# Order of w_out against two query pairs, and key-score buffers, in a one-layer encoder step with product-key experts

**Profile.** How to read it: one execution, slowest core, us unless ns; L and a number is a source line. 1 busy time by engine, 2 the same in 40 slices (tenths; PEclk the granted TensorE clock), 3 DMA queues, 4 the chain that set the end, 5 groups by cost and what they waited for, 6 DMA issues and landing times.

```text
span 2630.6 us, 29221 instructions
## 1 busy us (share of the span) xinstructions
PE 2321.7 (88%) x11802; PEld 1684.9 (64%) x11802; DVE 1470.8 (56%) x2342; ACT 376.1 (14%) x657; POOL 678.1 (26%) x470
## 2 busy tenths in 40 slices
PE   8999999988964698888697799899999999999980
PEld 8999999947621588777697799544444444444430
DVE  3333333254588978677564470355555555555578
ACT  3444333321000211000031140000000000000001
POOL 2000000000154623222101100234334444444452
PEclk9999999998987699999898999999999999999995
DMA  6444444465999899999958948899999999999994
GB/s 248 145 147 146 144 146 146 154 255 209 422 397 364 325 400 396 420 421 416 421 202 336 420 163 306 339 418 418 418 419 414 421 417 415 420 417 421 413 396 202
DMA packets 129924, 861.41 MB, mean 327 GB/s; under 512 B 14752, under 2 KB 14880, under 8 KB 33824
## 3 DMA queue, kind: packets, MB, share of 16 engines
q1 hardware_dynamic: 63360, 425.88, 41.3%
q0 software_dynamic: 56960, 408.97, 37.8%
q10 hardware_dynamic: 9504, 25.17, 2.5%
HBM read 833.75 MB, written 26.21 MB: 327 GB/s over the span
## 4 chain that ended last, share of the span: by engine, by line
DMA 44%; PE 32%; DVE 13%; issue 6%; POOL 4%; ACT 2%; DVEq 0%; ACTq 0%; SPq 0%; POOLq 0%
DMA scratch<-peer_v,idx_v 26%; DMA arena<-peer_u,idx_u 13%; PE bank L1243 8%; DVE scratch L1635 5%; PE bank L963 4%; PE bank L964 3%; PE bank L967 3%; DMA ln_rows<-u_tiles 3%; POOL arena L574 2%; PE bank L1085 2%; PE bank L1226 2%; PE bank L985 2%; PE bank L981 2%; PE bank L982 2%; DVE arena L1574 1%
## 5 line engine op out<-in xcount | busy, mean ns | idle before, releaser
L1574 DVE CUSTOM_DVE_ANT_0 arena<-arena,x 128x2048 f32<-128x2048 f32 x256 | 583.4, 2287 | 206.7 <-DMA arena<-peer_u,idx_u 206.5
L574 POOL DMA_INDIRECT arena<-peer_u,idx_u x256 | 333.6, 1303 | 625.4 <-DVE dots L1574 575.6
L1635 DVE SCALAR_TENSOR_TENSOR scratch<-scratch,gate 128x2048 f32<-128x2048 f32 x112 | 263.3, 2351 | 383.5 <-DMA scratch<-peer_v,idx_v 382.7
L589 POOL DMA_INDIRECT scratch<-peer_v,idx_v x112 | 272.2, 2430 | 465.9 <-DVE scratch L1635 454.8
L1243 PE MATMUL bank<-scratch,ln_rows 128*128 128x128 f32 x2048 | 244.3, 279 | 50.0 <-DMA ln_rows<-u_tiles 35.2
L1243 PE MATMUL bank<-scratch,cache 128*128 128x128 f32 x2048 | 243.3, 278 | 48.4 <-DMA cache<-u_tiles 48.4
L1243 PEld LDWEIGHTS bank<-scratch,ln_rows 128*128 128x128 f32 x2048 | 236.7, 195 | 55.9 <-DMA ln_rows<-u_tiles 40.9
L1243 PEld LDWEIGHTS bank<-scratch,cache 128*128 128x128 f32 x2048 | 235.8, 194 | 53.9 <-DMA cache<-u_tiles 53.9
L1286 DVE TENSOR_TENSOR arena_rounded<-arena,w_high 128x1024 fp32r<-128x1024 f32 x96 | 114.3, 1229 | 266.7 <-ACT w_high L656 266.7
L1263 PE MATMUL bank<-ln_rows,scratch 128*128 128x512 f32 x512 | 232.7, 597 | 9.9 <-DVE arena L1609 9.9
L1263 PE MATMUL bank<-cache,arena 128*128 128x512 f32 x512 | 230.2, 592 | 0.0
(11 more groups left out here) (209 smaller groups left out, 2852.2 us busy)
## 6 DMA issues: line engine op xcount, KB each, us to landing
ln_rows<-u_tiles SPq DMA_DIRECT2D x64, 1024.0 KB
cache<-u_tiles SPq DMA_DIRECT2D x64, 1024.0 KB
ln_rows<-peer_v SPq DMA_DIRECT2D x64, 1024.0 KB
cache<-peer_v SPq DMA_DIRECT2D x64, 1024.0 KB
arena<-w_heads SPq DMA_DIRECT2D x32, 1024.0 KB, 5.0
arena<-w_out SPq DMA_DIRECT2D x24, 1024.0 KB, 7.7
arena<-w_heads SPq DMA_DIRECT2D x8, 2048.0 KB, 8.6
arena<-w_q SPq DMA_DIRECT2D x16, 1024.0 KB, 9.5
```

The costliest lines, as they stand in the source:

```text
L574: pool.indirect_dma_start(out=u_row[k % U_SLOTS], out_offset=None, in_=peer_u, in_offset=bass.IndirectOffsetOnAxis(ap=idx_u[:, p % 2, k:k ...
L589: pool.indirect_dma_start(out=v_row[slot], out_offset=None, in_=peer_v, in_offset=bass.IndirectOffsetOnAxis(ap=idx_v[:, q % 2, k:k + 1], a ...
L1574: dve.tensor_tensor_reduce(u_row[slot], u_row[slot], x1[:, 0 if p < H else 2, :], 1.0, 0.0, ALU.mult, ALU.add, dots[:, p % 2, k:k + 1]).th ...
L1635: dve.scalar_tensor_tensor(out=residual2, in0=v_row[slot], scalar=coef[:, GROUPS_DENSE + q, k:k + 1], in1=residual2, op0=ALU.mult, op1=ALU ...
```

**Old kernel.**

| What | Value |
| --- | --- |
| time, median of 3 runs | 2635.32 us (2633.76 to 2635.41) |
| the profiled execution's own time, and its span | 2632.29 us, 2630.6 us |
| busy share: PE, PEld, DVE, ACT, POOL | 88%, 64%, 56%, 14%, 26% |
| HBM traffic | 861.41 MB moved, mean 327 GB/s |
| chain that ended last, by engine | DMA 44%, PE 32%, DVE 13%, issue 6% |
| gathers of u, L574 on POOL | x256, idle before 625.4 us, of which 575.6 us for the dots of L1574 |
| dots, L1574 on DVE | 583.4 us busy, mean 2287 ns; idle before 206.7 us, almost all for the gathered rows |

**Computes.**

```python
x = layer_norm(alpha * x + mixed @ w_out, ln1_g, ln1_b)       # mixed: both attention halves
q = (x @ w_q).reshape(n, 8, 2, 128)                           # 8 heads, two halves
s = einsum('nhcd,hckd->nhck', q, subkeys)                     # 128 key scores for each half
s1, i1 = top_k(s[:, :, 0], 16); s2, i2 = top_k(s[:, :, 1], 16)
top, pos = top_k(s1[..., None] + s2[..., None, :], 16)        # 16 experts for each head
g = softmax(top)
act = gelu(einsum('nd,nhkd->nhk', x, u_tab[eidx])) * g        # u_tab, v_tab: 16384 rows of 2048
x = layer_norm(alpha * x + einsum('nhk,nhkd->nd', act, v_tab[eidx]), ln2_g, ln2_b)
```

**Change tried.** TensorE projects only the first two query pairs of block 0, then w_out for blocks 1 and 2, then the last two pairs of block 0, whose weights now come through the ring. Block 0's key scores of pairs 0 and 3 keep the old buffer; pairs 1 and 2 have buffers of their own in the space of block 0's attention output. ScalarE copies pairs 2 and 3 after the first two heads' gelu, around LayerNorm 1 of blocks 1 and 2. On VectorE the choice of the third pair goes from head 2's dots, ahead of LayerNorm 1 of blocks 1 and 2, to behind it, among half of head 3's dots.

```diff
-        key_scores = [[cache[:, 3, :]...] * 4, [flat[:, 3 * ROW + j * 1024:...] for j in range(4)]]
+        after = [flat[:, 3 * ROW + j * 1024:3 * ROW + (j + 1) * 1024]... for j in range(6)]
+        old_keys = cache[:, 3, :].rearrange("p (c l k) -> p c l k", c=2, l=LANES)
+        key_scores = [[old_keys, after[0], after[1], old_keys], after[2:6]]
 # SyncE
-            with sp.Fori(1, 4) as j:
-                for i in range(4):
-                    sp.wait_ge(query_done[0], (j - 1) * 4 + i + 1)
-                    sp.dma_start(wq_slot[i], w_q[j * 4 + i]).then_inc(wq_loaded[i], 16)
+            for i in range(4):
+                sp.wait_ge(query_done[0], i + 1)
+                sp.dma_start(wq_slot[i], w_q[4 + i]).then_inc(wq_loaded[i], 16)
             for i in range(16):
                 if i < RING:
-                    sp.wait_ge(query_done[0], 3 * 4 + i + 1)
+                    sp.wait_ge(query_done[0], 4 + i + 1)
                 else:
                     sp.wait_ge(wo_used[1], i - RING + 1)
                 sp.dma_start(wq_slot[i % RING], w_out[i]).then_inc(ring_loaded[i % RING], 16)
+            for i in range(8):
+                if i < RING:
+                    sp.wait_ge(wo_used[1], 16 - RING + i + 1)
+                else:
+                    sp.wait_ge(query_done[0], 8 + i - RING + 1)
+                sp.dma_start(wq_slot[i % RING], w_q[8 + i]).then_inc(ring_loaded[i % RING], 16)
             for i in range(16):
                 if i < RING:
-                    sp.wait_ge(wo_used[1], 16 - RING + i + 1)
+                    sp.wait_ge(query_done[0], 16 - RING + i + 1)
...
 # ScalarE
-                if grp == 0:
-                    act.wait_ge(half_read[grp], j + LEAD)
+                if grp == 0 and j == 3:
+                    act.wait_ge(half_read[grp], 1 + LEAD)
...
             copies(0)
             copies(1)
             gate_numerators(0, 0)
-            copies(2)
-            for i in range(2):
-                copy_query(0, 3, i)
             gate_numerators(0, 1)
...
             activate(0)
             activate(1)
-            for i in range(2):
-                copy_keys(0, 3, i)
-            gate_numerators(0, 2)
-            activate(2)
+            copies(2)
             ln1_deviation(1)
+            copies(3)
             ln1_scale(1)
             copy_x1T(1)
...
+            activate(2)
+            gate_numerators(0, 2)
             activate(3)
 # TensorE
-            with pe.Fori(0, 4) as j:
+            with pe.Fori(0, 2) as j:
...
                 project_out(1, g, wq_slot[i % RING], out_banks(n))
+            for j in range(2, 4):
+                for i in range(2):
+                    for c in range(2):
+                        m = 16 + (j - 2) * 4 + 2 * i + c
+                        pe.wait_ge(ring_loaded[m % RING], m // RING * 16 + 16)
+                        project_query(0, j, i, c, wq_slot[m % RING])
+                for i in range(2):
+                    score_keys(0, j, i)
...
 # VectorE
-            dots_and_choice(2, 0, 2)
+            dots_of(2, 0, 7)
             add_residual(1, 2, out_banks(2), 3 * 4)
+            dots_of(2, 7, 10)
             add_residual(1, 3, out_banks(3), 4 * 4)
             ln1_moments(1)
-            dots_of(3, 0, 2)
+            dots_of(2, 10, 12)
             ln1_shift(1)
-            dots_of(3, 2, 6)
+            dots_of(2, 12, 14)
             ln1_affine(1, 0)
-            dots_of(3, 6, 10)
+            dots_of(2, 14, 16)
             ln1_affine(1, 1)
-            dots_of(3, 10, 16)
+            dots_and_choice(3, 0, 2, K // 2)
+            dots_of(3, K // 2, K)
             dots_and_choice(4, 0, 3)
```

More of the change, by code:

```diff
@@ L148, in build @@
         queryT = cache[:, 2, :].rearrange("p (a n) -> p a n", a=2)
-        key_scores = [[cache[:, 3, :].rearrange("p (c l k) -> p c l k", c=2, l=LANES)] * 4,
-                      [flat[:, 3 * ROW + j * 1024:3 * ROW + (j + 1) * 1024]
-                       .rearrange("p (c l k) -> p c l k", c=2, l=LANES) for j in range(4)]]
+        after = [flat[:, 3 * ROW + j * 1024:3 * ROW + (j + 1) * 1024].rearrange("p (c l k) -> p c l k", c=2, l=LANES)
+                 for j in range(6)]
+        old_keys = cache[:, 3, :].rearrange("p (c l k) -> p c l k", c=2, l=LANES)
+        key_scores = [[old_keys, after[0], after[1], old_keys], after[2:6]]
         scratch = sb("scratch", [P, 9728])
@@ L1180, in _ @@
             for i in range(2):
-                pe.wait_ge(query_copied[0][i], 4 + LEAD)
+                pe.wait_ge(query_copied[0][i], 2 + LEAD)
             pe.wait_ge(diff_normed, 6)
@@ L1197, in _ @@
                         m = j * 4 + 2 * i + c
-                        pe.wait_ge(ring_loaded[m % RING], ((16 + m) // RING) * 16 + 16)
+                        pe.wait_ge(ring_loaded[m % RING], (24 + m) // RING * 16 + 16)
                         project_query(1, j, i, c, wq_slot[m % RING])
@@ L1588, in dots_of, with dots_and_choice @@
                     dot(p * K + k)
-            def dots_and_choice(p, grp, j):
+            def dots_and_choice(p, grp, j, dots=K):
                 at = [0]
                 def rows(every=False):
-                    if at[0] < K:
-                        upto = K if every else min(at[0] + 2, K)
+                    if at[0] < dots:
+                        upto = dots if every else min(at[0] + 2, dots)
                         dots_of(p, at[0], upto)
```

**Outcome.** The edit cost 0.93% of the run time.

The kernel after the change takes 2659.79 us (median of 7 runs, 2657.2 to 2660.82); the kernel before 2635.36 us (8 runs). The ratio is 1.0093, 95% interval 1.0082 to 1.0104: slower by about 24 us, outside the range forecast. The profiled execution has a span of 2656.4 us against 2630.6 us.

The account below looks back on a forecast made before the run. DMA engines and the chain of gathers were taken to bound the kernel from about 640 to 1305 us. Of 13.0 + 4.4 = 17.4 us idle DMA, half was taken back, leaving about 8 us won: 2627 us, range 2611 to 2645.

Parts of the forecast that it names:

- TensorE is not the limit, the DMA engines and the chain of gathers are: From about 640 to 1305 us DMA engines and the chain of gathers bound the kernel; TensorE waits 23.03 and 53.66 us.
- The bytes are the same, and what can be won or lost is idle DMA: From about 640 to 1305 us the change removes no work and moves the same bytes; only idle DMA can be won.
- 17.4 us of idle DMA are there to be won, and half of it is kept: Idle DMA of 0.26 of 50 us and 0.11 of 40 us, 13.0 + 4.4 us; half taken back, about 8 us won.
- the 13.0 us: The larger part of the 17.4 us of idle DMA to be won: 0.26 of 50 us.
- The half that is taken back: TensorE waits longer for the first residual and for ScalarE between tile groups, leaving DMA partly idle: half of 17.4 us lost.
- The tiles of u come 40 us earlier: Queries of blocks 1 and 2 and the u tiles come about 40 us earlier, most of that off the path.
- The 48 dots instead of 58: VectorE reaches LayerNorm 1 of blocks 1 and 2 with 48 dots done instead of 58.
- The tiles may not run past the gather chain: The tiles of u may not pass tile 60 before the chain of gathers gets there.
- The way to end slower: GpSimd stands at the fifth head's indices copy; three late gathers, 10 us of empty chain and longer waits give 2645 us.
- The later stages carry the difference to the end: After the gather stretch, later stages carry the gain of about 8 us to the end unchanged.

**Why the prediction was wrong.**

The prediction was 2627 us, faster by 8; the change made the kernel slower by 24 us (2635.4 to 2659.8, ratio 1.0093, interval 1.0082 to 1.0104).

The main cause, shown by a run: in ScalarE's program the scale of LayerNorm 1 for blocks 1 and 2 now stands behind the copy of block 0's last query pair, and that pair waits for weights that load beside the gathers. VectorE, which does the dots of the gathered rows, stands 12.05 us for the scale, and GpSimd issues no gather for 18.72 us. With only the scale put ahead of that copy the kernel took 2646.1 us, so this order costs 10 us by the ratios (1.0093 to 1.0053) or 14 us by the medians, of the 24. It leaves a rest of 9 to 14 us whose cause is not shown.

Step by step:

- *TensorE is not the limit, the DMA engines and the chain of gathers are.* Held. After the change TensorE meets a new wait of 37.69 us, because ScalarE copies the first queries of blocks 1 and 2 only after the gelu of a head whose dots are late. With three of these query pairs copied before the gelus, and the scale ahead as well, that wait shrank to 12.96 us and the tiles of u came 17 us earlier than with the scale ahead alone, but the time went only from 2646.1 to 2644.8 us, with overlapping intervals; without the scale ahead it went from 2659.8 to 2653.8 us, with intervals that overlap too. So moving this wait is worth 6 us at most by the medians. TensorE's waiting as a whole was not taken away: it came back between the groups of tiles (86.0 and 87.7 us in sum).
- *The bytes are the same, and what can be won or lost is idle DMA.* Held: in the kernel before, the kernel after and six variants, 262 to 263 MB were moved between 640 us and the 144th dot, the last that block 0's picks wait for before they are spread, in 663 to 699 us, at mean rates from 395 down to 376 GB/s. The kernel after stands at 381.
- *17.4 us of idle DMA are there to be won, and half of it is kept.* This is the step that failed. From 640 us to the 144th dot the DMA engines stood idle for about 20 us before, 41 us after, and still 27 us with the scale ahead (shares of 0.97, 0.94 and 0.96). Near 850 us, where the 13.0 us were to come from, the idle time grew (a DMA share of 0.54 for 30 us where the kernel before has 0.71), for here filling TensorE's hole did not fill the DMA queues, since VectorE, which frees the gather buffers, was made to wait. The prediction looked at ScalarE only for its releases between groups of tiles. It put the order of ScalarE around LayerNorm 1 at nothing, though the diff puts the copies of two query pairs there, one right ahead of the scale.
- *The half that is taken back stands for TensorE's longer wait for the first residual (VectorE must add w_out's first result for blocks 1 and 2 before TensorE goes on) and its waits between groups of tiles.* Named rightly and, as far as the windows show, sized too small. TensorE's wait for the first residual went from 23.03 to 43.47 us. Even with the scale ahead, 2.8 MB less were moved up to 760 us and 2.9 MB less from 1040 to 1303 us than in the kernel before, an estimated 13 us at 420 GB/s, where the prediction has about 9. Between the two the filled hole won 1.1 MB, about 3 us, and not 17.4.
- *The tiles of u come 40 us earlier.* Wrong: they start 9 us later (1021.28 against 1012.17). The transposes of blocks 1 and 2 did come 26 us earlier. The 48 dots instead of 58 hold for the last affine step of LayerNorm 1; its first comes after 46 instead of 54.
- *The tiles may not run past the gather chain.* Held: TensorE stands 19.54 and 19.40 us between groups of tiles, and with the tiles brought forward up to 36.08 us.
- *The way to end slower: GpSimd stands at the fifth head's indices until the third choice is done, 10 us, to 2645 us.* The wait came, 15.92 us, but no gain shows when it is removed: with those indices copied later the kernel took 2657.3 us, no change that the runs show, and with the scale ahead as well 2645.5 us, as without.
- *The later stages carry the difference to the end.* Held: 26.9 us late at the 144th dot, 25.8 us at the end of the span.

Open is the rest, 9 to 14 us by the ratios (1.0035 and 1.0053 in the best variants). The traces show where it appears, not what single step makes it: with the scale ahead the chain of dots is 19.5 us ahead of the kernel before at the 41st dot, where the kernel before is already in the third choice and this one has it still to come, 7.0 us late at the 65th, when LayerNorm 1 and that choice are done in both kernels, 16.6 us late at the 97th and 11.9 us late at the 144th. By bytes it lies in the two places above, TensorE's wait for the first residual and its waits between groups of tiles, where the weights or tiles stop loading and the gathers alone do not fill the DMA engines (a share of 0.88 from 700 to 730 us, 1.01 before). This is read from the windows and not tested: no run shortened TensorE's wait for the first residual, or put the third choice back ahead of LayerNorm 1.

**What to carry to other kernels.**

Before work is moved to fill one engine's hole, write down the new order on every engine in between, the lightly used one first: ScalarE is busy 14% of the span here, and yet a copy of 0.4 us, waiting in front of a scale of 5.7 us that others needed, cost 10 to 14 us. Then look for the place where the filled hole comes out again: TensorE's wait of 53.66 us went, and its waits for the first residual, for a copy and between groups of tiles grew. In a stretch bound by transfers with a fixed number of bytes, judge a reordering by the mean DMA rate over the whole stretch up to the next common release; a filled hole on TensorE counts for nothing if the engine that frees the buffers waits instead.

**What the runs showed of the hardware.**

Where the tiles of u (issued by SyncE) and the gathered rows (issued by GpSimd) load together, both advance at the same pace: in the kernel after, TensorE starts a tile at 1121.14, 1126.12 and 1131.10 us and VectorE a dot at 1118.23, 1123.20 and 1128.18 us, one megabyte of each every 4.97 us. The two DMA queues between 1110 and 1140 us, GpSimd's gathers (q0) and SyncE's tiles (q1), at 421 GB/s together (packets, MB, share of 16 engines):

```profile
q0 software_dynamic: 864, 6.28, 50.5%
q1 hardware_dynamic: 866, 6.32, 50.4%
```

The Trainium skill, "DMA: Bandwidth & Descriptors", section "Queues, rings and completion order", says that each DMA engine takes turns between the queues that have work, a packet at a time; the equal shares of these two queues agree with that. So tiles that start earlier slow the dots beside them: 4.97 us apart with tiles, while between dots 24 and 28 of the kernel before they stood (769.76 - 759.81) / 4 = 2.5 us apart, with almost nothing but gathers loading (4.57 of 4.59 MB between 757 and 770 us).
